# A one-core hybrid decoder block: queries written in reverse order, one stored copy of the attention bias, and the two score products in row halves of the array

## The diff under test

The query unit is written by one instruction into one tile `qT`, token order reversed. With reversed query rows, row p of the bias tile is the stored vector shifted up by p, so one copy of 384 numbers per head is stored and the read back takes the row step of one number. The store is put behind chunk 2 and chunk 3 ahead of the wait for the store. The score products take 64 partitions each, n = 0 from the lower half of the array's rows and n = 1 from the upper, into two PSUM banks that lie side by side (`both`); each head's scores have a pair of banks and two pairs take turns, so the wait for VectorE goes back one more head. The attention output is written in reverse on the way out, which restores the order. The two clears on GpSimd are gone, and what waited for them waits for the recurrence's gate products instead; a wait for GpSimd's constants is added on TensorE after the first prnn unit.

```diff
-        qz = [tile(7), tile(8)]
+        qT = tile(7)
...
+        both = [ctx.enter_context(nc.psum_tensor(f"banks{i}", [P, 2, 512], F32)) for i in (2, 4)]
...
-        scratch = nc.dram_tensor("bias_scratch", (H, head_size), F32, kind="Internal").ap()
+        scratch = nc.dram_tensor("bias_scratch", (H, DIFFS), F32, kind="Internal").ap()
...
+            chunk(2)
             eng.wait_ge(s["bias_vector_ready"], 1)
-            eng.dma_start(scratch.rearrange("h (q m) -> h q m", q=P)[:, :, 0:DIFFS],
-                          bias_vec.rearrange("h (a m) -> h a m", a=1).to_broadcast([H, P, DIFFS])
-                          ).then_inc(s["bias_vector_stored"], 16)
-            chunk(2)
+            eng.dma_start(scratch[:, :], bias_vec).then_inc(s["bias_vector_stored"], 16)
+            chunk(3)
             eng.wait_ge(s["bias_vector_stored"], 16)
-            back = bass.AP(scratch.tensor, scratch.offset + P - 1, [[DIFFS, P], [head_size, H], [1, T]])
-            eng.dma_start(tb[:, :, :], back).then_inc(s["bias_tile_loaded"], 16)
+            shifted = bass.AP(scratch.tensor, scratch.offset, [[1, P], [DIFFS, H], [1, T]])
+            eng.dma_start(tb[:, :, :], shifted).then_inc(s["bias_tile_loaded"], 16)
...
-            eng.wait_ge(s["gates_done"], KC)
-            eng.memset(qz[0][HD:P, :, :], 0.0).then_inc(s["query_zeros_ready"], 1)
-            eng.wait_ge(s["query_zeros_ready"], 1)
-            eng.memset(qz[1][0:HD, :, :], 0.0).then_inc(s["query_zeros_ready"], 1)
...
-                    eng.wait_ge(s["query_zeros_ready"], 2)
-                    eng.activation(qz[0][0:HD, f:f + 2, :], halves(ps)[0:HD], ACT.Copy, scale=HD ** -0.5)
-                    ins = eng.activation(qz[1][HD:P, f:f + 2, :], halves(ps)[HD:P], ACT.Copy, scale=HD ** -0.5)
+                    eng.wait_ge(s["gates_done"], KC)
+                    ins = eng.activation(qT[:, f:f + 2, ::-1], halves(ps), ACT.Copy, scale=HD ** -0.5)
...
-                eng.activation(oT[:, h, :], bank[6][:, 0:T], ACT.Copy
+                eng.activation(oT[:, h, ::-1], bank[7][:, 0:T], ACT.Copy
...
-                if h >= 1:
-
-                    eng.wait_ge(s["scores_ready"], h)
+                if h >= 2:
+
+                    eng.wait_ge(s["scores_ready"], h - 1)
+                half = [slice(0, HD), slice(HD, P)]
                 for n in range(2):
-                    eng.matmul(bank[2 + h % 2][:, n * T:(n + 1) * T], qz[n][:, h, P:T], kT[:, h, :],
-                               start=True, stop=True)
+                    eng.matmul(both[h % 2][:, n, 0:T], qT[half[n], h, 0:P], kT[half[n], h, :], start=True, stop=True)
                 for n in range(2):
-                    ins = eng.matmul(bank[4][:, n * P:(n + 1) * P], qz[n][:, h, 0:P], kT[:, h, 0:P], start=True, stop=True)
+                    ins = eng.matmul(both[h % 2][:, n, T:T + P], qT[half[n], h, P:T], kT[half[n], h, 0:P],
+                                     start=True, stop=True)
...
             eng.wait_ge(s["heads_squared"], 1)
+            eng.wait_ge(s["constants_ready"], 7)
```

More of the change, by code:

```diff
@@ L101 @@
 bias_rows_loaded x_again_loaded out_stored
-identity_ready constants_ready query_zeros_ready bias_rows_cleared gates_turned_cleared
+identity_ready constants_ready bias_rows_cleared gates_turned_cleared
 down_biases_cleared job_tiles_cleared
@@ L224, in hybrid_block @@
         jobi = sb("jobi", [1, 64], I32)
-        bank = [ctx.enter_context(nc.psum_tensor(f"bank{i}", [P, 512], F32)) for i in range(8)]
+        edge = [ctx.enter_context(nc.psum_tensor(f"bank{i}", [P, 512], F32)) for i in (0, 1)]
+        both = [ctx.enter_context(nc.psum_tensor(f"banks{i}", [P, 2, 512], F32)) for i in (2, 4)]
+        last = [ctx.enter_context(nc.psum_tensor(f"bank{i}", [P, 512], F32)) for i in (6, 7)]
+        bank = edge + [two[:, n, :] for two in both for n in range(2)] + last
         def halves(ps):
@@ L232, in quarters @@
             return ps[:, :].rearrange("p (a b) -> p a b", a=4)
-        head_size = P * (DIFFS + 1)
-        scratch = nc.dram_tensor("bias_scratch", (H, head_size), F32, kind="Internal").ap()
+        scratch = nc.dram_tensor("bias_scratch", (H, DIFFS), F32, kind="Internal").ap()
         s = {n: sem(n) for n in SIGNALS}
@@ L312, in _ @@
             first_late = STREAM.index(("gr", 0))
-            for i in range(3, len(STREAM)):
+            for i in range(4, len(STREAM)):
                 chunk(i)
@@ L534, in weights_out @@
                 eng.wait_ge(s["weights_turned"], h + 1)
-                eng.activation(wT[:, :], bank[5][:, 0:384], ACT.Copy).then_inc(s["weights_out"], 1)
+                eng.activation(wT[:, :], bank[6][:, 0:384], ACT.Copy).then_inc(s["weights_out"], 1)
             def head_out(h):
                 eng.wait_ge(s["head_done"], h + 1)
-                eng.activation(oT[:, h, :], bank[6][:, 0:T], ACT.Copy
+                eng.activation(oT[:, h, ::-1], bank[7][:, 0:T], ACT.Copy
                                ).then_inc(s["head_out"], 1)
@@ L754, in scores_in @@
                 s0 = sc[:, b, 512:768].rearrange("p (n k) -> p n k", n=2)
-                ps0 = bank[4][:, 0:T].rearrange("p (n k) -> p n k", n=2)
                 if h == 0:
                     eng.wait_ge(s["bias_tile_loaded"], 16)
-                link(eng.tensor_tensor(s1, halves(bank[2 + b]), tb[:, h:h + 1, :].to_broadcast([P, 2, T]), ALU.add))
-                link(eng.tensor_tensor(s0, ps0, tb[:, h:h + 1, P:T].to_broadcast([P, 2, P]), ALU.add))
+                link(eng.tensor_tensor(s1, both[b][:, :, 0:T], tb[:, h:h + 1, :].to_broadcast([P, 2, T]), ALU.add))
+                link(eng.tensor_tensor(s0, both[b][:, :, T:T + P], tb[:, h:h + 1, P:T].to_broadcast([P, 2, P]), ALU.add))
                 eng.tensor_reduce(st[:, b, 8:10], s1, AX_X, ALU.max)
@@ L1118, in turn_weights @@
                     eng.wait_ge(s["weights_out"], h)
-                eng.transpose(bank[5][:, 0:P], wm[:, 256:384], ident[:, :])
-                eng.transpose(bank[5][:, P:2 * P], wm[:, 0:P], ident[:, :])
-                eng.transpose(bank[5][:, 2 * P:3 * P], wm[:, P:2 * P], ident[:, :]).then_inc(s["weights_turned"], 1)
+                eng.transpose(bank[6][:, 0:P], wm[:, 256:384], ident[:, :])
+                eng.transpose(bank[6][:, P:2 * P], wm[:, 0:P], ident[:, :])
+                eng.transpose(bank[6][:, 2 * P:3 * P], wm[:, P:2 * P], ident[:, :]).then_inc(s["weights_turned"], 1)
             def head(h):
@@ L1128, in head @@
                 v = [vS[:, t, h * VD:(h + 1) * VD] for t in range(TT)]
-                eng.matmul(bank[6][:, 0:P], v[0], wT[:, 0:P], start=True, stop=True)
-                eng.matmul(bank[6][:, P:T], v[0], wT[:, P:T], start=True, stop=False)
-                eng.matmul(bank[6][:, P:T], v[1], wT[:, T:T + P], start=False, stop=True
+                eng.matmul(bank[7][:, P:T], v[0], wT[:, 0:P], start=True, stop=True)
+                eng.matmul(bank[7][:, 0:P], v[0], wT[:, P:T], start=True, stop=False)
+                eng.matmul(bank[7][:, 0:P], v[1], wT[:, T:T + P], start=False, stop=True
                            ).then_inc(s["head_done"], 1)
```

## The computation

```
h = rms_norm(x); proj = h @ w_in                      # xr, gate, q, k, v, two branch gates
y_rnn = RG-LRU(conv(xr)) * gelu(gate)                 # block-diagonal gates, a scan over time
for each head (8), each of two halves n (64 wide):
    s[n] = q[n] @ k[n].T * 64**-0.5 + bias[bucket(q_pos - k_pos)]    # causal mask
    p[n] = softmax(s[n])
o = (p[0] - lam * p[1]) @ v;  y_att = rms_norm(o) * (1 - lam_init)
x = x + (g0 * (y_rnn @ w_proj_rnn) + g1 * (y_att @ w_proj_att)) @ w_out
x = x + top-4-of-32 clamped-SwiGLU experts(rms_norm(x));  return rms_norm(x)
```

## Where the time went without the edit

| | |
|---|---|
| median of 3 runs | 1304.40 us (1304.38 to 1305.17) |
| profiled execution | 1305.62 us, of which the span from first to last instruction is 1303.9 us |
| mean granted TensorE clock | 0.989 of full speed |
| PE busy | 1241.0 us (95%), 5484 matmul records |
| DVE, ACT, POOL busy | 262.7, 229.2 and 10.6 us |
| chain that ended last, by engine | PE 71%, DMA 25%, DVE 3%, ACT 1% |

### Profiler output for the unedited kernel

The page is one execution under the profiler, slowest core; times in us unless marked ns, Lnnn a source line. Parts: engine busy times, 40 slices in busy tenths (PEclk is TensorE's granted clock), DMA queues, the critical chain, the costliest instruction groups (busy, mean ns, idle before and its releaser), DMA issues.

```text
span 1303.9 us, 13849 instructions
## 1 busy us (share of the span) xinstructions
PE 1241.0 (95%) x5484; PEld 573.5 (44%) x5484; DVE 262.7 (20%) x573; ACT 229.2 (18%) x466; POOL 10.6 (1%) x20
## 2 busy tenths in 40 slices
PE   7499999999899999999999999999999999999996
PEld 6358889877433333333333333333333333333332
DVE  4300745161421111111111111111111111111112
ACT  3022233200211121111111111111111111111113
POOL 1000000000000000000000000000000000000000
PEclk9799999999999999999999999999999999999998
DMA  7743753347359999999999999999999999999992
GB/s 201 171 154 111 306 229 106 142 186 272 145 226 429 428 430 427 428 429 429 427 429 429 428 428 428 430 427 429 429 428 428 428 430 427 429 429 429 428 393 114
DMA packets 56123, 452.99 MB, mean 347 GB/s; under 512 B 7516, under 2 KB 9670, under 8 KB 31526
## 3 DMA queue, kind: packets, MB, share of 16 engines
q1 hardware_dynamic: 56102, 452.70, 84.5%
HBM read 450.06 MB, written 2.62 MB: 347 GB/s over the span
## 4 chain that ended last, share of the span: by engine, by line
PE 71%; DMA 25%; DVE 3%; ACT 1%; issue 0%; SPq 0%; ACTq 0%
PE bank L1220 43%; DMA w_down_sb<-in_w_down_e 19%; PE bank L1056 14%; PE bank L1339 4%; PE bank L1062 4%; DMA w_down_sb<-in_w_in 3%; DMA w_up_sb<-in_w_up_e 2%; PE bank L1238 1%; PE bank L1299 1%; DVE arena L827 1%; DMA w_down_sb<-in_w_out 1%; PE bank L1309 1%; PE bank L1092 1%; PE bank L1109 0%; DVE arena L746 0%
## 5 line engine op out<-in xcount | busy, mean ns | idle before, releaser
L1220 PE MATMUL bank<-w_down_sb,arena 128*64 128x512 f32 x1024 | 229.5, 597 | 14.8 <-DMA w_down_sb<-in_w_down_e 14.1
L1220 PE MATMUL bank<-arena 128*64 128x512 f32 x1032 | 242.3, 595 | 0.0
L1220 PE MATMUL bank<-w_up_sb,arena 128*64 128x512 f32 x1024 | 235.2, 598 | 3.5 <-DMA w_up_sb<-in_w_up_e 3.5
L1056 PE MATMUL bank<-arena,w_down_sb 128*128 128x256 f32 x1024 | 225.5, 381 | 2.6 <-DMA w_down_sb<-in_w_in 1.4
L1056 PEld LDWEIGHTS bank<-arena,w_down_sb 128*128 128x128 f32 x1024 | 194.8, 191 | 30.7 <-DMA w_down_sb<-in_w_in 1.8
L1220 PEld LDWEIGHTS bank<-w_down_sb,arena 128*64 128x64 f32 x1024 | 74.0, 138 | 166.0 <-issue 142.5
L1220 PEld LDWEIGHTS bank<-w_up_sb,arena 128*64 128x64 f32 x1024 | 68.4, 136 | 141.2 <-issue 125.1
L1220 PEld LDWEIGHTS bank<-arena 128*64 128x64 f32 x1032 | 71.1, 137 | 133.6 <-issue 131.6
L1220 PE MATMUL bank<-w_gate_sb,arena 128*64 128x512 f32 x512 | 116.7, 598 | 0.0
L994 DVE TENSOR_SCALAR arena<-bank 128x512 f32<-128x512 f32 x32 | 22.1, 692 | 312.8 <-PE bank L1220 312.8
L991 DVE TENSOR_TENSOR arena<-arena 128x512 f32<-128x512 f32 x32 | 22.1, 692 | 267.3 <-ACT arena L620 267.3
(11 more groups left out here) (225 smaller groups left out, 580.6 us busy)
## 6 DMA issues: line engine op xcount, KB each, us to landing
w_up_sb<-in_w_up_e SPq DMA_DIRECT2D x64, 2048.0 KB, 21.4
w_down_sb<-in_w_down_e SPq DMA_DIRECT2D x64, 2048.0 KB, 23.5
w_gate_sb<-in_w_gate_e SPq DMA_DIRECT2D x32, 2048.0 KB, 24.7
arena<-in_w_gate_e SPq DMA_DIRECT2D x32, 2048.0 KB, 22.2
w_down_sb<-in_w_in SPq DMA_DIRECT2D x14, 2048.0 KB, 9.0
w_down_sb<-in_w_proj_rnn SPq DMA_DIRECT2D x2, 2048.0 KB, 7.9
w_down_sb<-in_w_proj_att SPq DMA_DIRECT2D x2, 2048.0 KB, 7.8
w_down_sb<-in_w_out SPq DMA_DIRECT2D x2, 2048.0 KB, 8.7
```

The lines of the kernel that those rows point to most:

```text
L1056: ins = eng.matmul(ps[:, n * T:(n + 1) * T], w[:, k, (2 * b + n) * P:(2 * b + n + 1) * P], rhs[:, k, :], start=(k == 0), stop=(k == KC - 1))
L1220: ins = eng.matmul(ps[b * JB:(b + 1) * JB, :], lhsT, w[:, h * CH:(h + 1) * CH], **flags)
```

## Timing with the edit

Change in run time: -1.7%.

| | before | after |
|---|---|---|
| median | 1304.39 us (1303.85 to 1305.17, 4 runs) | 1282.42 us (1281.15 to 1283.77, 4 runs) |
| profiled execution | 1305.62 us, span 1303.9 us | 1283.77 us, span 1282.0 us |
| mean granted TensorE clock | 0.989 | 0.995 |
| PE and POOL busy | 1241.0 and 10.6 us | 1236.8 and 7.0 us |

The ratio over the runs is 0.9826 [0.9809, 0.9843]; by the medians the changed kernel is 22.0 us faster. The forecast was 1283.5, with 1280.5 to 1288.0 as its range. Of the runs further down, two of the twelve with the row halves alone were disturbed (1456.44 and 4523.28 us); they count in its median and not in its ratio.

What follows compares the result with a forecast made beforehand. A late chunk 2 behind the bias store stalled TensorE in a front part whose savings reach the end in full, ahead of rate-limited expert loads. 17.8 + 1.5 + 1.6 = 20.9 us off 1304.40 gave 1283.5, range 1280.5 to 1288.0.

Steps and rivals of the forecast that it cites:

- The store and chunk 2: At the first v unit: chunk 2, ahead of a 12 KB store, lands in time; the 17.8 us wait goes entirely.
- the share of 0.45: DMA share from 41.0 to 55.7 us before the change, read as half the engines on the store, half idle.
- The clock: In v: without the wait TensorE's granted clock does not fall, and all 64 passes take 27.46 us, saving 1.5 us.
- The row halves: In each head's scores: overlap saves 0.655 us, mode changes cost 0.38; net 0.28 a head, 1.6 us over six heads.
- the 1.0 that the forecast named as its sign: Sign of being right: one head's scores take about 1.0 us from the first product to the transposes.
- full overlap without a price: Rival on the scores: halves overlap fully with no drain, gain 3.9 us, time 1281.2 us; chance 0.15.
- no overlap: Rival on the scores: the two products run one after the other, drains cost 2.4 us, time 1287.5 us; chance 0.15.
- the wait for head 0's weights: TensorE's wait after heads 0 and 1, which takes up their savings: from 0.64 to about 1.2 us.
- The covered edits: Read back hidden with 50 us to spare; reversed query and `oT` writes, even if doubled, cost nothing.
- a clock that falls elsewhere: One of the signs of being wrong: TensorE's granted clock falls at some other place.
- the sum of 20.9: Total gain forecast: 17.8 for the store and chunk 2, 1.5 for the clock, 1.6 for the row halves.
- slowest rival: Read back becomes the stall: from about 42 us long, over 0.2% slower; at 45 us, 1307.2 us; chance 0.03.

Runs made afterwards that it cites:

- the row halves alone: Changed kernel with the big store of 128 copies, SP's old order and forward queries, which put the wait at v back: 1304.09 us, ratio 0.9982.
- The part alone: Kernel before with the one stored copy, new order on SP and reversed queries, scores still on the full array: 1285.42 us, ratio 0.9839.
- the pair of experiments on size and order: Changed kernel with SP's old order, small store: 1284.46 us, ratio 0.9829; kernel before with the new order, big store: 1302.06 us, ratio 0.9972.
- the wait moved: Kernel before with chunk 2 ahead of its big store and chunk 3 ahead of the wait for it: 1302.06 us, ratio 0.9972.
- the experiment with the 14 products: Changed kernel with 14 small extra, unread products on TensorE at the start alone: 1282.19 us, ratio 0.9818.
- the scores by half: Changed kernel with each head's four score products ordered by half, both of n = 0 ahead of both of n = 1: 1284.47 us, ratio 0.9826.
- Seven products that nobody reads: Changed kernel with seven extra products of 256 columns in the gaps of the routing alone: 1279.65 us, ratio 0.9795.

## Afterwards

### Why the prediction was right, point by point

**The store and chunk 2** (17.8 us forecast, 17.8 measured). The part alone gave the gain without any change to the scores, and the pair of experiments on size and order shows the cause: the big store holds up whatever chunk is issued behind it, until about 5.3 us after its own end. That it occupies half of the queues was read from the share of 0.45. The packets of the kernel before bear it out, from 33 to 41, 41 to 54 and 54 to 61.2 us:

```profile
DMA packets 786, 1.46 MB, mean 182 GB/s; under 512 B 8, under 2 KB 274, under 8 KB 786
...
DMA packets 434, 0.67 MB, mean 52 GB/s; under 512 B 0, under 2 KB 433, under 8 KB 433
...
DMA packets 1312, 1.92 MB, mean 267 GB/s; under 512 B 24, under 2 KB 740, under 8 KB 1312
```

A chunk is 1024 packets of 2 KB; a packet of the store has 1.5 KB. In the first stretch 512 packets of 2 KB move, half of chunk 2, beside the store. In the second none does, though the other half is still to come: all packets but one are the store's, and the share of 0.45 says that more than half of the engines' time is idle. The rest of the chunk follows from 54 us on, with the store's end. The forecast put the two edits on one term; the runs say that the small store alone would do.

**The clock** (1.5 forecast, 1.51 measured). v runs all its 64 passes in 27.46 us with a granted clock of 1.00. With the wait put back, v was long again (30.38 in the row that is 27.63 without it), and with the wait moved, the two units behind it were 2.07 us longer than the two ahead.

**The row halves** (0.28 a head and 1.6 in all forecast, 0.31 and 1.8 measured). Steps are 8.91 or 8.92 us in every version with row halves and 9.21 or 9.22 in those without. Had the halves overlapped at no other cost, each head would have saved 0.655; so 0.35 went elsewhere, close to the 0.38 worked out from the earlier trace rows. The rows place nearly all of it at the two borders between full and half array. The 32 passes ahead of the scores take 7.00 us to the first score (157.52 to 164.52) where they took 6.91 (179.15 to 186.06), 0.09 more. The scores take 0.86 to the first transpose instead of 0.655, 0.20 more. The second transpose follows the first after 0.16 (156.47 to 156.63) instead of 0.11, 0.05 more. That is why the scores came to 0.86 and not to the 1.0 that the forecast named as its sign. That the price is the change of mode itself fits these places; no run varies the mode by itself. The rivals of full overlap without a price and of no overlap both fall. For heads 0 and 1 nothing came out, as forecast: the wait for head 0's weights grew from 0.64 to 1.35 us (about 1.2 forecast), and stayed at 0.64 with the DMA part alone.

**The covered edits.** The read back had some 60 us to spare. The reversed copy of the queries takes 597 ns each, four where there were eight of half the size, and the reversed write of `oT` 366 ns for 364. Neither came up on the path.

**What the forecast left out.** Two terms of opposite sign, and neither is shown to be the change's doing. The first unit of xr was 1.7 us shorter. Over the twelve profiles it took 7.17 us in seven and 8.81 to 9.00 in five, with old and new order on SP in both groups. The same 2 us of it, in the kernel before and in the changed kernel:

```profile
14.00:16.00 2.00, 2.00 (x7) 1.55 (x6) 0.00 (x0) 0.00 (x0) 0.00 (x0) 1.00 1.05 391
...
14.00:16.00 2.00, 2.00 (x11) 1.74 (x11) 0.00 (x0) 0.00 (x0) 0.00 (x0) 1.00 1.05 398
```

Seven passes against eleven: the unit of before began at about the pace of the six passes at a listed clock of 0.50 in the experiment with the 14 products. The 1.00 listed for it does not fit that pace. So the two lengths are the two levels of the clock at the start of xr; what sets the level there is open.

The routing gave back 1.4 us, by a clock of 0.54 in it. But the clock fell in the routing of the kernel before as well, to 0.66, and in the changed kernel with the scores by half it did not fall at this place:

```profile
350.00:355.00 5.00, 4.13 (x20) 3.23 (x21) 3.09 (x17) 0.50 (x2) 0.00 (x0) 0.66 1.00 429
...
335.00:340.00 5.00, 3.30 (x20) 1.49 (x20) 4.37 (x24) 2.12 (x4) 0.00 (x0) 1.00 0.78 328
```

From the second transposes to the jobs it took 17.51 us before, 18.92 and 17.72 in the two profiles of the changed kernel, and 16.19 with the scores by half. So the falls differ from profile to profile, and my sentence on what would make the prediction wrong, a clock that falls elsewhere, names something that the kernel before had too. The three forecast terms came to 21.1 us (17.8, 1.5 and 1.8); that the spans (21.9) and the medians (22.0) lie so near to the sum of 20.9 is in part luck, since 1.7 and 1.4 nearly cancel.

One sum in the forecast is off. At 45 us of read back its slowest rival comes by its own terms to 1310.0 us (a wait of 25.0, the 1.5 of the clock, less 20.9), not 1307.2; the forecast does not depend on it.

### What to carry to other kernels

When a load is late, look at what stands ahead of it in the queues and how long that lasts with how much of them busy; a long transfer with low GB/s and a DMA share near one half is worth making smaller, and reordering alone hands the wait to the next load. For products that use half of the array's rows, count the time around the pair as well as the overlap: here it took back more than half. After removing a wait, look at the granted clock in the short-work stretches that follow, and in more than one profile: here the routing took 16.2 to 18.9 us, a range wider than the whole gain of the row halves. Seven products that nobody reads may narrow that; the runs make it likely and do not show it.

### What was unexpected of the hardware

- Products on the two row halves did not follow the program's order between the halves: with both products of n = 0 written first, the four loads of L1107 still came ahead of the four of L1108.
- Shifted reads that overlap in 12 KB of DRAM run at 290 to 325 GB/s, while the store of 1024 rows of 384 numbers needed 32.6 and 36.0 us for its 1.5 MB.
- The first unit of xr takes either 7.17 or 8.81 to 9.00 us, by the clock at its start. Extra products ahead of it did not settle which: with them it took 7.17 in one profile and 8.81 in another. What sets the clock's level there is open.
